# Mask writes and the reload of x move from ScalarE's DMA queue to SyncE's, the bias rows to a later place

**Trace summary.** One profiled execution on the slowest core, in us unless ns is written; L12 is line 12 of the kernel. 1 busy time (PEld: TensorE's weight loads), 2 busy tenths in 40 slices (PEclk: granted clock), 3 DMA queues, 4 the chain that ended last, 5 costly groups with the idle time before them and its releaser, 6 DMA issues. The chain is left out here.

```text
span 1762.7 us, 28489 instructions
## 1 busy us (share of the span) xinstructions
PE 1521.3 (86%) x10637; PEld 1298.3 (74%) x10637; DVE 1031.7 (59%) x2135; ACT 722.1 (41%) x1302; POOL 477.4 (27%) x334
## 2 busy tenths in 40 slices
PE   5798979989989489996389999999998987549998
PEld 5785969978989379996267777776766766338886
DVE  2434989848998888898314444444454555344332
ACT  4445412253322242231115555556555655355431
POOL 2120313612436303354321011011223233052321
PEclk9998989999999799999669999999999998769999
DMA  7722353121375302232472224401111122294542
GB/s 241 221 81 48 96 89 110 57 79 56 81 268 135 108 1 73 73 94 75 120 185 52 53 59 110 109 14 44 36 53 42 54 67 75 77 225 147 167 148 94
DMA packets 183119, 172.71 MB, mean 98 GB/s; under 512 B 58975, under 2 KB 155367, under 8 KB 182463
## 3 DMA queue, kind: packets, MB, share of 16 engines
q1 hardware_dynamic: 176974, 153.57, 31.4%
q10 hardware_dynamic: 4984, 15.24, 3.0%
q0 software_dynamic: 1024, 2.10, 0.4%
HBM read 109.35 MB, written 58.19 MB: 95 GB/s over the span
## 5 line engine op out<-in xcount | busy, mean ns | idle before, releaser
L762 PE MATMUL psum<-xh,wh 128*128 128x384 f32 (+1 forms) x1040 | 345.2, 332 | 19.6 <-ACT hst L708 12.8
L762 PE MATMUL psum<-xh,wl 128*128 128x384 f32 (+1 forms) x1040 | 342.2, 329 | 0.0
L762 PE MATMUL psum<-xl,wh 128*128 128x384 f32 (+1 forms) x1040 | 342.2, 329 | 0.0
L1352 ACT ACTIVATE pts<-psT 128x512 f32<-128x512 f32 (+1 forms) x302 | 166.8, 572 | 265.4 <-PE psT L1653 243.5
L762 PEld LDWEIGHTS psum<-xh,wh 128*128 128x128 f32 x1040 | 198.2, 191 | 22.3 <-ACT hst L708 13.4
L1532 DVE CUSTOM_DVE_ANT_0 L<-psU,mask 128x512 f32<-128x512 f32 (+3 forms) x260 | 143.6, 592 | 117.1 <-PE psU L1647 114.8
L1669 PE MATMUL psO<-pts,vs 128*64 128x128 f32 x2176 | 180.3, 287 | 27.2 <-ACT pts L1352 27.2
L762 PEld LDWEIGHTS psum<-xl,wh 128*128 128x128 f32 x1040 | 198.1, 190 | 0.0
L762 PEld LDWEIGHTS psum<-xh,wl 128*128 128x128 f32 x1040 | 197.9, 190 | 0.0
L893 DVE TENSOR_SCALAR_CACHE_REDUCE hit<-scores,T 128x1792 bf16<-128x1792 f32 (+8 forms) x120 | 184.6, 1539 | 11.7 <-issue 0.9
L1653 PE MATMUL psT<-cst,L 128*128 128x128 f32 x1105 | 170.5, 283 | 13.3 <-ACT L L1380 12.0
(11 more groups left out here) (268 smaller groups left out, 2608.1 us busy)
## 6 DMA issues: line engine op xcount, KB each, us to landing
wst<-in_w_in SPq DMA_DIRECT2D x28, 512.0 KB
wst<-in_w_in SPq DMA_DIRECT2D x32, 256.0 KB
qt<-d_q SPq DMA_DIRECT2D x16, 512.0 KB, 4.1
xst<-in_x_prompt SPq DMA_DIRECT2D x15, 512.0 KB, 3.8
xr<-in_x_prompt SPq DMA_DIRECT2D x15, 512.0 KB, 4.4
out_y_prompt<-fin SPq DMA_DIRECT2D x15, 512.0 KB, 2.9
gate<-d_ga SPq DMA_DIRECT2D x17, 256.0 KB, 4.3
d_mix<-mix SPq DMA_DIRECT2D x17, 256.0 KB, 2.2
```

The lines of the kernel that those rows point to most:

```text
L762: last = nc.tensor.matmul(u[:, 0:k * P], a[:, w % 2, cc, :], x[:, s0:s0 + k, cc, :], start=(cc == 0 and e == 0), stop=(cc == KC - 1 and e ...
L1352: A.activation(out, src, ACT.Copy).then_inc(act_pt, 1)
```

**Timings so far.**

| | us |
|---|---|
| median of 3 runs (lowest to highest) | 1762.36 (1761.51 to 1764.36) |
| the profiled execution's own time | 1764.36 |
| its span | 1762.7 |
| TensorE busy | 1521.3 (86%) |
| VectorE busy | 1031.7 (59%) |
| ScalarE busy | 722.1 (41%) |
| GpSimd busy | 477.4 (27%) |
| projection matmuls (line 762), first to last start | 124.6 to 823.8 |
| bias rows d_r issued (line 669) | 222.3 |
| reload of xh issued (line 677) | 498.9 to 509.1 |
| most moved in one slice of 44 us (slice 12 of 40, 485 to 529 us) | 268 GB/s |

**Computes.**

```python
def project(xn, w_in):
    h = xn @ w_in
    ua, ub, gc, q, k, v, ga, iq, ik, iw = jnp.split(h, PROJ_SPLITS, axis=-1)
    u = ua * jax.nn.sigmoid(ub)
    ...

def sparse_attend(q, iq, iw, qpos, k_all, v_all, ik_all, rel_bias, topk):
    s = jnp.einsum('bthd,bsd->bths', iq, ik_all)
    score = jnp.einsum('bth,bths->bts', iw, jax.nn.relu(s))
    score = jnp.where(admissible[None], score, -jnp.inf)
    _, idx = lax.top_k(score, topk)          # 256 keys of 2064 for each query
    ...                                      # gather, T5 bias, softmax, weighted sum
```

**Patch.** All masks are now issued by SyncE, those of the first two groups in its loop over the chunks, after the weight load of the chunk ahead of which the next group's scores stand. The reload of x goes to SyncE as well, ahead of the second half's first chunk: after the stores of the first half's last chunk and after a weight load. The bias rows d_r (1.5 MB) stay on ScalarE, and are issued ahead of the second group's scores and no longer ahead of chunk 4.

```diff
-        def write_masks(eng, g):
-
-            for k, i in enumerate(GROUPS[g]):
-                eng.wait_ge(mask_ready, selected(g) + k + 1)
-                eng.dma_start(t.d_mask[i, :, 0:width(i)], scores[:, score_col(g, k):].bitcast(bf16)[:, 0:width(i)])\
-                   .then_inc(mask_out[k], 16)
...
+            def write_masks(g):
+                for k, i in enumerate(GROUPS[g]):
+                    sp.wait_ge(mask_ready, selected(g) + k + 1)
+                    sp.dma_start(t.d_mask[i, :, 0:width(i)], scores[:, score_col(g, k):].bitcast(bf16)[:, 0:width(i)])\
+                      .then_inc(mask_out[k], 16)
             for n, (h, c) in enumerate(uses):
                 if 4 <= n + 2 < len(uses):
                     load_w(n + 2)
+                if SCORE_AT.get((h, c)):
+                    write_masks(SCORE_AT[h, c] - 1)
+                if n == NCHUNK:
+
+
+                    for b in range(len(HALVES[0])):
+                        s0, k = slots(0, b)
+                        sp.wait_ge(pe_job, jobs.index(("proj", 0, NCHUNK - 1, b)) + 1)
+                        for i in range(min(s0 + k, HALF) - 1, s0 - 1, -1):
+                            sp.dma_start(mem.xh[:, i].rearrange("p c t -> p (c t)").bitcast(f32), t.d_xh[i]).then_inc(x_ld[i], 16)
+                            sp.dma_start(mem.xl[:, i].rearrange("p c t -> p (c t)").bitcast(f32), t.d_xl[i]).then_inc(x_ld[i], 16)
                 for m, (job, kind, j, hh, b) in enumerate(staged_jobs):
                     if m >= 2 and (hh, max(jobs[job][2], 1 - hh)) == (h, c):
                         store_staged(m)
...
-            write_masks(sp, len(GROUPS) - 1)
+            write_masks(len(GROUPS) - 1)
...
-            masks_at = {min(n for n, j in enumerate(jobs) if j[0] == "score" and j[1] in GROUPS[g]): g - 1 for g in range(1, len(GROUPS))}
-
-            rows_at = {jobs.index(("proj", 0, NCHUNK - 1, b)): b for b in range(len(HALVES[0]))}
-            bias_rows_at = first[0, 4]
+            second_scores = min(n for n, j in enumerate(jobs) if j[0] == "score" and j[1] in GROUPS[1])
+
             for n, job in enumerate(jobs):
                 if n in w_turn:
                     high(w_turn[n])
-                if n == bias_rows_at:
+                if n == second_scores:
                     act.dma_start(t.d_r.rearrange("t h x -> h t x"), mem.rrow[:, :].unsqueeze(1).to_broadcast([NH, P, BANDX]))\
                       .then_inc(r_out, 16)
-                if n in masks_at:
-                    write_masks(act, masks_at[n])
                 act.wait_ge(pe_job, n + 1)
-                if n in rows_at:
-                    s0, k = slots(0, rows_at[n])
-                    for i in range(min(s0 + k, HALF) - 1, s0 - 1, -1):
-                        act.dma_start(mem.xh[:, i].rearrange("p c t -> p (c t)").bitcast(f32), t.d_xh[i]).then_inc(x_ld[i], 16)
-                        act.dma_start(mem.xl[:, i].rearrange("p c t -> p (c t)").bitcast(f32), t.d_xl[i]).then_inc(x_ld[i], 16)
```

**Effect.** Change in run time: +1.1%.

The changed kernel takes 1782.68 us (median of 5 runs, 1777.43 to 1783.83) against 1762.36 us (5 runs): the ratio is 1.0107, with a 95% interval from 1.0086 to 1.013, so it is slower by about 19 us (20.3 us between the medians). The profiled execution took 1779.65 us and its span is 1778.0 us, 15.3 us more than before.

What follows compares the result with a forecast made beforehand. The prediction took VectorE's way through its three score groups as the bound, with slack on TensorE. Plus 7 us at the second group minus 1.5 at the third gave about 5.5 us: 1768 us, between 1762 and 1777.

Steps and rivals of the forecast that it cites:

- what d_r costs the masks: Second group: weights and d_r cost an estimated 3 to 8 us; with the later issue VectorE resumes about 7 us later.
- The masks behind SyncE's stores and weight load: Second group: masks issued some 1.5 us later, behind SyncE's third store of ut and a 512 KB weight load.
- The gain at the third group: Third group: ScalarE, freed from its 15.1 us wait, makes the first two r tiles early: minus 1.5 us.
- The reload: Change of halves: TensorE resumes near 528 us, some 15 us later, hidden by slack; outlasting it could add up to 8 us.

Runs made afterwards that it cites:

- d_r put back: The changed kernel with d_r issued again ahead of chunk 4, masks and reload still on SyncE: 1769.34 us, ratio 1.005.

**Why the prediction was wrong.**

The direction was right, the size was not: 1768 us was forecast, with 1777 as the upper end, and 1782.68 us came out.

The main cause of the slowdown is the new place of the bias rows d_r, just ahead of the second of VectorE's three score groups, where the first group's masks have to leave the score buffer. Moving that one transfer, and nothing else, took the kernel from 1762.53 to 1777.74 us (ratio 1.0106); all three moves together give 1.0107; and with all three moves but d_r later still, after the last scores, the kernel took 1755.89 us (0.9969).

**The term that was mis-sized: what d_r costs the masks.** The prediction saw that d_r and a weight load would move in the same microseconds as the masks, priced both at a few hundred GB/s, and let VectorE resume 7 us later. It resumed 14.5 us later, at 389.3 instead of 374.8 us, because the first mask needed 29.3 us to land instead of 2.9. d_r moves at about 51 GB/s with the DMA engines half busy, so its 1.57 MB take an estimated 31 us; in the changed kernel it was issued at 354.1 us and its last packets moved between 386 and 388 us. That stood in the trace of the kernel before, in the 4 us windows behind the issue at 222.3 us (share 0.49, 63 or 64 GB/s with all that moved beside it) and in stores of 96 KB that landed in 13.7 and 18.3 us, against a median of 2.2 us where d_r was out of their way. A few hundred GB/s fits the slice in which x is reloaded (268 GB/s), but not this transfer.

The Trainium skill, in "DMA: Bandwidth & Descriptors", section "Why a DMA increments its semaphore by 16 and not by 1", says that a transfer is spread over the largest number of DMA engines, up to 16, that divides the size of the slowest dimension (leaving out those of size 1) on both its sides. For d_r that dimension is the 8 heads, hence 8 engines; the measured share of 0.49 agrees. The same page, under "Issuing engines are not separate DMA queues", says that all issuers run on the same 16 engines; the runs agree, since VectorE resumed at 389.3 us with d_r and the masks on two queues and at 388.9 us with both on one. No run gave d_r another shape, so it is shown that d_r holds the masks back, but not that its spread over 8 engines is the reason.

**The step that was missing: what d_r did at its old place.** The prediction took the moment at which ScalarE and TensorE come to the second group, near 372 us, as given. In the kernel before, d_r held up the stores of q, ScalarE waited 19.4 and 12.3 us for them, and TensorE behind it. Without d_r there TensorE arrives 18 us earlier (at 353.8 us in the changed kernel, at 371.6 us before), and the masks can go out as soon as VectorE has them. With d_r out of both places VectorE began the second group at 365.3 us, 9.5 us earlier than in the kernel before, and the kernel was 6.6 us faster. The change thus contained a gain, and the place to which d_r went took more than it back.

**The masks behind SyncE's stores and weight load.** With the masks alone moved to SyncE VectorE idled 4 us longer at the second group, at the lower end of the 3 to 8 us that the prediction gave to the load and d_r together. The kernel took 1764.32 us, ratio 1.0015.

**The gain at the third group** was forecast as 1.5 us, since ScalarE no longer waits for the masks. With the masks alone on SyncE it was there (idle time 0.16 us instead of 1.59). In the changed kernel it became a loss of 1.6 us (3.22 us idle): the late reload delays TensorE, TensorE delays the stores ahead of the masks in SyncE's order, and the masks go out only at 613.4 us. The prediction judged the two moves one by one; with d_r in its old place the two together gave a ratio of 1.005, singly 1.0008 (reload) and 1.0015 (masks).

**The reload** was forecast to let TensorE resume near 528 us, some 15 us later, and to hide in the slack before the third group. Moved alone it did hide: TensorE waited 15.1 us instead of 3.3 and resumed 9.6 us later (520.1 against 510.5 us), and the kernel took 1761.69 us (ratio 1.0008). In the changed kernel TensorE resumed at 536.4 us, 25.9 us later: 11.4 us of that is the longer wait (14.7 us), the rest is the delay that it brought from the second group. In that kernel the reload was not hidden altogether, since with the masks on SyncE it made the loss at the third group.

VectorE's slower end of the first group (below) did not enter the prediction. In the changed kernel it is hidden behind the masks; with d_r out of the way VectorE goes on without a pause, so there this late end is what sets the start of the second group.

**What to carry to other kernels.**

Price a transfer that is to be moved from what the trace shows behind its own issue: the DMA share, the GB/s, and the landing times of its neighbours there. In this kernel a share of one half that lasted for tens of microseconds (0.49 to 0.56) marked a transfer that delayed what landed beside it, on either queue; such a transfer belongs where nobody waits for a store. When a transfer is taken from one place, ask as well what it had held up there, since what arrives earlier then may meet it again.

**What the runs showed of the hardware that was not expected.**

A transfer of 1.57 MB with 8 source partitions (d_r) held back 516 KB masks on the same queue (34.3 us to landing) and on the other queue (29.3 us): in both cases they landed at about 389 us, though the DMA share was only 0.56 from 354 to 387 us (changed kernel). Without d_r in their way the same masks, issued by SyncE, landed in 2.6 to 7.8 us.

VectorE finishes the first group at 351.7 to 354.0 us where d_r is issued ahead of chunk 4 (the kernel before, d_r put back, the masks alone, the reload alone), and at 363.7 to 365.1 us in the three others, where TensorE and GpSimd are further along by then. It does not wait longer: its same 242 instructions from the group's first score to its last mask are busy for 179.2 us in the kernel before and for 189.8 us in the changed one, while GpSimd's busy time in that stretch grows from 70.1 to 80.9 us. One scan of VectorE with the same shape, 128x2048, took 4.42 us in the kernel before and 6.45 us in the changed one, where two products of GpSimd filled 341.68 to 349.12 us beside it (VectorE's timeline of each kernel, then GpSimd's of the changed one):

```profile
329.01 4.42 DVE L1001 TENSOR_TENSOR_SCAN run<-hit 128x2048 f32<-128x2048 bf16 x1
```

```profile
338.85 6.45 DVE L1001 TENSOR_TENSOR_SCAN run<-hit 128x2048 f32<-128x2048 bf16 x1
...
341.68 7.44 POOL L655 TENSOR_TENSOR lst<-fst,sig 128x384 f32<-128x384 f32 x2 [0.65 <-ACT fst L710]
```

That work of the two engines on SBUF slows both would fit, since the same product took 1.01 us at 361.49 us in the kernel before, when VectorE stood idle. But a product of GpSimd, from 331.51 us on, lay beside the end of the shorter scan too, and the three instructions that write the masks became shorter (11.5 us in the kernel before, 7.5 us in the changed one). No run here isolated the cause.
